# Expert rows added onto h by accumulating DMAs, and finished tokens normalised and stored inside the experts' stage

**Profiler page.** One profiled execution on the slowest core, in us unless ns is written; L12 is line 12 of the kernel. 1 busy time (PEld: TensorE's weight loads), 2 busy tenths in 40 slices (PEclk: granted clock), 3 DMA queues, 4 the chain that ended last, 5 costly groups with the idle time before them and its releaser, 6 DMA issues. The chain is left out here.

```text
span 2596.4 us, 47219 instructions
## 1 busy us (share of the span) xinstructions
PE 2165.6 (83%) x13933; PEld 1871.7 (72%) x13934; DVE 1481.4 (57%) x2589; ACT 1256.6 (48%) x2380; POOL 483.7 (19%) x428
## 2 busy tenths in 40 slices
PE   3999999999999948999999659899999999998000
PEld 3998899898899836788888547778777777876000
DVE  5675667776667755666666543434444344443667
ACT  5555555555555534455455334444544454453333
POOL 2000000000000011322222222222223223231553
PEclk9999999999999978999999869999999999999555
DMA  4100110100010125334334267766767566662998
GB/s 150 34 33 32 36 53 32 40 32 32 32 57 32 40 71 165 139 137 144 139 145 145 81 210 247 263 208 205 244 233 242 188 228 232 225 218 104 346 357 333
DMA packets 214814, 382.08 MB, mean 147 GB/s; under 512 B 29505, under 2 KB 146241, under 8 KB 214786
## 3 DMA queue, kind: packets, MB, share of 16 engines
q1 hardware_dynamic: 185826, 284.95, 31.3%
q0 software_dynamic: 24352, 80.02, 9.6%
q10 hardware_dynamic: 4608, 16.78, 1.6%
HBM read 263.68 MB, written 118.02 MB: 147 GB/s over the span
## 5 line engine op out<-in xcount | busy, mean ns | idle before, releaser
L106 PE MATMUL proj<-u_hi,w_lo 128*128 128x256 f32 x1792 | 524.2, 293 | 57.4 <-ACTq L422 28.4
L107 PE MATMUL proj<-u_lo,w_hi 128*128 128x256 f32 x1792 | 507.1, 283 | 0.0
L108 PE MATMUL proj<-u_hi,w_hi 128*128 128x256 f32 x1792 | 506.9, 283 | 0.0
L106 PEld LDWEIGHTS proj<-u_hi,w_lo 128*128 128x128 f32 x1792 | 343.4, 192 | 77.9 <-issue 53.4
L107 PEld LDWEIGHTS proj<-u_lo,w_hi 128*128 128x128 f32 x1792 | 343.7, 192 | 1.2
L108 PEld LDWEIGHTS proj<-u_hi,w_hi 128*128 128x128 f32 x1792 | 343.6, 192 | 0.0
L106 PE MATMUL gu<-gu_hi,x_lo 128*128 (+1 forms) x680 | 280.6, 413 | 10.0 <-DVE gu_lo L1536 6.9
L108 PE MATMUL gu<-gu_hi,x_hi 128*128 (+1 forms) x680 | 272.0, 400 | 0.0
L107 PE MATMUL gu<-gu_lo,x_hi 128*128 (+1 forms) x680 | 272.0, 400 | 0.0
L1384 POOL DMA_INDIRECT xg<-u_rows,idx x88 | 86.0, 978 | 622.6 <-DMA idx<-lists 604.7
L817 POOL MEMSET zeros<- 128x1056 int32 x1 | 1.0, 978 | 947.0 <-POOLq L114 947.0
(11 more groups left out here) (287 smaller groups left out, 4762.6 us busy)
## 6 DMA issues: line engine op xcount, KB each, us to landing
y_rows<-ys SPq DMA_DIRECT2D x84, 512.0 KB
gu_raw<-in_w_gate SPq DMA_DIRECT2D x32, 1024.0 KB, 5.6
gu_raw<-in_w_up SPq DMA_DIRECT2D x32, 1024.0 KB, 8.1
dn_raw<-in_w_down SPq DMA_DIRECT2D x32, 1024.0 KB, 10.1
xt<-in_x SPq DMA_DIRECT2D x34, 512.0 KB, 4.6
mt<-mixT SPq DMA_DIRECT2D x34, 512.0 KB, 4.5
x_tile<-in_x SPq DMA_DIRECT2D x34, 512.0 KB, 5.1
h_rows<-h_tile SPq DMA_DIRECT2D x32, 512.0 KB, 2.6
```

The lines of the kernel that those rows point to most:

```text
L106: pe.matmul(out, w_lo, x_hi, start=first, stop=False)
L107: pe.matmul(out, w_hi, x_lo, start=False, stop=False)
L108: return pe.matmul(out, w_hi, x_hi, start=False, stop=last)
```

**Timings so far.**

| what | value |
|---|---|
| time, median of 3 runs (lowest, highest) | 2603.64 us (2600.02, 2608.48) |
| span of the profiled execution | 2596.4 us |
| TensorE busy | 2165.6 us, 83% |
| VectorE busy | 1481.4 us, 57% |
| ScalarE busy | 1256.6 us, 48% |
| GpSimd busy | 483.7 us, 19% |
| DMA, read and written | 263.68 MB and 118.02 MB, mean 147 GB/s |
| expert blocks (results stored to y_rows) | 84 |
| expert changes (loads of a gate weight) | 32 |

**Reference program.**

```python
def hierarchical_moe(xt, w_group_router, w_expert_router, w_gate, w_up, w_down):
    ...                      # top-1 group, then top-2 experts in it: experts, tokens, weights
    xb = xt[row_tok].reshape(n_blocks, MOE_BLOCK, D)          # blocks of 128 rows of one expert
    def expert_block(args):
        xblk, e = args
        hid = jax.nn.silu(xblk @ w_gate[e]) * (xblk @ w_up[e])   # 1024 -> 2 x 256
        return hid @ w_down[e]                                   # 256 -> 1024
    y = yb.reshape(P, D) * row_w[:, None].astype(xt.dtype)
    return jnp.zeros_like(xt).at[row_tok].add(y)

h = h + mix @ w_out
h = h + hierarchical_moe(rms_norm(h, norm2_g), ...)
out = rms_norm(h, final_g)
```

**Patch.** The expert lists get seven more lists ("bins") and carry the token's weight beside its number. A token is also entered in the bin that tells after which expert its last row is added. In the experts' stage ScalarE and VectorE weight the result rows as they take them from PSUM, and GpSimd adds them onto the rows of h in DRAM with an indirect accumulating DMA. In the same loop each block also has room for one tile of finished tokens: GpSimd gathers it from h, ScalarE squares and sums, GpSimd takes the root (a power of -0.5), VectorE scales, and GpSimd scatters it to the output. The plan says in which block which tile is due; blocks with none go through the same steps with row numbers beyond the bound. Tiles that are not due before the last block are done in a short loop of four per turn behind it. The stage `combine` and y_rows are gone.

```diff
 NT = T // P
 LIST = T + P
+BINS_END = (7, 15, 23, 28, 29, 30, 31)
+BINS = len(BINS_END)
+NS = E + BINS + 1
...
                 step.wait(v)
                 chained(v.tensor_copy(slot[:, 0:TOP], ei[:, 0:TOP]))
-                step.step(v.tensor_scalar(hot[:, 0], iota_e[:], slot[:, 0:1], None, ALU.is_equal))
-                chained(v.tensor_scalar(hot[:, 1], iota_e[:], slot[:, 1:2], None, ALU.is_equal))
-                chosen_done.by(v.tensor_tensor(chosen[:], hot[:, 0], hot[:, 1], ALU.add))
+                chained(v.tensor_tensor(slot[:, 2:3], slot[:, 0:1], slot[:, 1:2], ALU.max))
+                chained(v.tensor_scalar(slot[:, 2:3], slot[:, 2:3], -float(BINS_END[GROUPS - 1]), 0.0, ALU.add, ALU.max))
+                chained(v.tensor_scalar(slot[:, 2:3], slot[:, 2:3], gif[:, 0:1], float(E), ALU.add, ALU.add))
+                chained(v.tensor_tensor(hot[:], iota_e[:].unsqueeze(1).to_broadcast([P, KEYS, NS]),
+                                        slot[:, 0:KEYS].unsqueeze(2).to_broadcast([P, KEYS, NS]), ALU.is_equal))
+                chained(v.tensor_tensor(sel[:, 0], hot[:, 0], hot[:, 1], ALU.add))
+                chosen_done.by(v.tensor_tensor(chosen[:], sel[:, 0], hot[:, 2], ALU.add))
...
+                step.step(v.tensor_tensor(sel[:], hot[:], rt[:, RANK:RANK + NS].unsqueeze(1)
+                                          .to_broadcast([P, KEYS, NS]), ALU.mult))
                 chained(v.tensor_tensor(seen[:], seen[:], chosen[:], ALU.add))
-                chained(v.tensor_reduce(slot[:, 2:4], sel[:], AX.X, ALU.add))
+                chained(v.tensor_reduce(slot[:, KEYS:2 * KEYS], sel[:], AX.X, ALU.add))
                 par = b % 2
-                chained(v.tensor_copy(slots[:, bass.ds(g * 2 + b, 1)].rearrange("p one n -> p (one n)"), slot[:])
-                        if not isinstance(g, int) else v.tensor_copy(slots[:, 2 * g + b], slot[:]))
...
+                chained(v.tensor_copy(entry[par][:, :, 0], tokf[:, par:par + 1].to_broadcast([P, KEYS])))
                 step.step(v.tensor_scalar(tokf[:, par:par + 1], tokf[:, par:par + 1], 2.0 * P, None, ALU.add))
-                slots_done.by(v.scalar_tensor_tensor(out=at[par][:], in0=slot[:, 0:2], scalar=float(LIST),
-                                                     in1=slot[:, 2:4], op0=ALU.mult, op1=ALU.add))
-
+                step.wait(v)
+                slots_done.by(v.scalar_tensor_tensor(out=at[par][:], in0=slot[:, 0:KEYS], scalar=float(LIST),
+                                                     in1=slot[:, KEYS:2 * KEYS], op0=ALU.mult, op1=ALU.add))
...
+            for n, e in enumerate(BINS_END):
+                step.step(v.tensor_scalar(ready_at[:, n:n + 1], end[:, e:e + 1], float(ADDS_OPEN), None, ALU.add))
+            BT = slice(E, E + BINS)
+            chained(v.tensor_tensor_scan(tile_end[:], nb[:, BT], zero[:, 0:BINS], 0.0, ALU.add, ALU.add))
+            chained(v.tensor_scalar(shift[:], nb[:, BT], -float(P), float(LIST), ALU.mult, ALU.add))
+            chained(v.tensor_scalar(due[:], step_no[:, 0:NBLK], ready_at[:, 0:1], nb[:, E:E + 1], ALU.is_ge, ALU.mult))
+            for n in range(1, BINS):
+                chained(v.tensor_scalar(part[:, 0:NBLK], step_no[:, 0:NBLK], ready_at[:, n:n + 1],
+                                        nb[:, E + n:E + n + 1], ALU.is_ge, ALU.mult))
+                chained(v.tensor_tensor(due[:], due[:], part[:, 0:NBLK], ALU.add))
+
+            chained(v.tensor_tensor_scan(got[:, 1:], one[:], due[:], 0.0, ALU.add, ALU.min))
+            chained(v.tensor_tensor(fresh[:], got[:, 1:], got[:, 0:NBLK], ALU.subtract))
...
-                        sp.sem_inc(begun.sem, 1)
+                        sp.sem_inc(begun, 1)
                         load_index(g * U + (b + U), b)
-                        for n in range(2):
-                            y_taken[n].wait(sp, g, b + 1)
-                        sp.sem_inc(begun.sem, 1)
-                        y_stored[b].by(sp.dma_start(y_blocks[g * U + b], ys[:, b]))
+                        y_added.wait(sp, g, b - 1)
+                        sp.sem_inc(begun, 1)
+                        load_slot(g, b)
+                        out_stored[b % 2].wait(sp, g, b // 2)
+                        sp.sem_inc(begun, 1)
+                        load_tile(g * U + b, cidx[b % 2][:], cidx_in[b % 2])
                         load = planned(sp, g * U + b, LOAD, 1)
                         with sp.If(load):
                             run = planned(sp, g * U + b, RUN, E - 4)
...
             def gather(b):
-                pool.sem_inc(begun.sem, 1)
-                gathered[b].by(pool.indirect_dma_start(xg[b][:], None, u_rows,
-                                                       bass.IndirectOffsetOnAxis(ap=idx[b][:, 0:1], axis=0)))
+                pool.sem_inc(begun, 1)
+                gathered[b].by(pool.indirect_dma_start(xg[b][:], None, u_rows, rows_of(idx[b]),
+                                                       bounds_check=T - 1, oob_is_err=False))
+
+            def gather_h(g, b):
+                q = b % 2
+                cidx_in[q].wait(pool, g, b // 2 + 1)
+                out_stored[q].wait(pool, g, b // 2)
+                y_added.wait(pool, g, b - 1)
+                pool.sem_inc(begun, 1)
+                h_in[q].by(pool.indirect_dma_start(hb[q][:], None, h_rows, rows_of(cidx[q]),
+                                                   bounds_check=T - 1, oob_is_err=False))
+
+            def root(total, squared, added, done, g, b):
+                squared.wait(pool, g, b + 1)
+                added.by(pool.tensor_tensor(total, total, eps[:], ALU.add))
+                added.wait(pool, g, b + 1)
+                done.by(pool.tensor_tensor(total, total, power[:], ALU.pow))
+
+            def store_out(g, b):
+                q = b % 2
+                h_scaled.wait(pool, g, b + 1)
+                pool.sem_inc(begun, 1)
+                out_stored[q].by(pool.indirect_dma_start(out, rows_of(cidx[q]), hb[q][:], None,
+                                                         bounds_check=T - 1, oob_is_err=False))
+
+            def add_y(g, b):
+                q = b % 2
+                for n in range(2):
+                    y_taken[n].wait(pool, g, b + 1)
+                y_added.wait(pool, g, b)
+                pool.sem_inc(begun, 1)
+                y_added.by(pool.indirect_dma_start(h_rows, rows_of(slot[q]), ys[:, q], None,
+                                                   compute_op=ALU.add))
...
+            for b in range(2):
+                y_added.by(pool.indirect_dma_start(h_rows, rows_of(spare), hb[b][:], None, compute_op=ALU.add))
+                y_added.wait(pool, 0, b - 1)
+            for s in (out_stored[0], out_stored[1], *t_stored):
+                s.by(pool.indirect_dma_start(out, rows_of(spare), hb[0][:], None, bounds_check=T - 1, oob_is_err=False))
             split_dn_lo(0, 0)
             n_iter = iterations(pool)
             with pool.Fori(0, NI) as g:
...
+                        gather_h(g, b)
                         split = planned(pool, g * U + b, SPLIT, 1)
                         with pool.If(split):
                             run = planned(pool, g * U + b, RUN, E - 1)
                             split_dn_lo(run + 1, pool.snap((run + 1) % 2, min_val=0, max_val=1))
+                        root(hss[:, b % 2:b % 2 + 1], h_squared, eps_added, rooted, g, b)
+                        store_out(g, b)
+                        add_y(g, b)
             for b in range(U):
                 pool.wait_ge(gathered[b].sem, n_iter * 16 + 16)
-                pool.sem_inc(begun.sem, 1)
+                pool.sem_inc(begun, 1)
+            pool.wait_ge(y_added.sem, n_iter * (16 * U) + 32)
+            pool.sem_inc(begun, 1)
+            n_tail = tail_turns(pool)
+            with pool.Fori(0, NTI) as t:
+                with pool.If(t < n_tail):
+                    for b in range(TAIL_U):
+                        tidx_in[b].wait(pool, t, 1)
+                        t_stored[b].wait(pool, t, 0)
+                        pool.sem_inc(begun, 1)
+                        t_in[b].by(pool.indirect_dma_start(xg[b][:], None, h_rows, rows_of(tidx[b]),
+                                                           bounds_check=T - 1, oob_is_err=False))
+                    for b in range(TAIL_U):
+                        root(tss[:, b:b + 1], t_squared, t_eps_added, t_rooted, t, b)
+                    for b in range(TAIL_U):
+                        t_scaled.wait(pool, t, b + 1)
+                        pool.sem_inc(begun, 1)
+                        t_stored[b].by(pool.indirect_dma_start(out, rows_of(tidx[b]), xg[b][:], None,
+                                                               bounds_check=T - 1, oob_is_err=False))
+                    pool.sem_inc(begun, 1)
 
...
             def take_y(g, b):
                 down_done.wait(a, g, 2 * b + 1)
-                y_stored[b].wait(a, g, 0)
```

(113 more changed lines are left out.)

295 lines of the change are left out of this document (126 added, 169 removed).

**Forecast.** TensorE limited the experts' stage before; afterwards a ring from block to block was to set the pace, mean 12.6 us for 84 blocks. 2604 - 156 + 218 = 2666 us; predicted 2660 us, range 2530 to 2790.

**Outcome.** The edit cost 20.5% of the run time.

The changed kernel takes 3134.16 us (median of 4 runs, 3131.98 to 3137.22) against 2605.36 us (2600.02 to 2608.48) before in the same runs: a ratio of 1.203 between the medians, and of 1.2047 as estimated from the single runs, with a 95% interval of 1.2025 to 1.2069. The forecast was 2660 us, 2530 to 2790: slower was right, the size was not. The profiled execution has a span of 3130.2 us against 2596.4, so 533.8 us are to be found.

What follows compares the result with a forecast made beforehand.

Steps and rivals of the forecast that it cites:

- Without the last stage 196 us go, 30 stay: Last stage, 2400 to 2596 us: its 196 us are removed, and tiles ending with the last experts keep 30 us.
- The tile work fits in busy time but forms a ring: Experts' stage: added work fits in busy time, but engines keeping their order link blocks; 84 blocks take 1058 us, 218 more.
- The ring is 10.5 us with no delay, 11.8 with some: Experts' stage, per block: add, gathers, landing of h, square, root, scaling and y take 10.5 us, or about 11.8 with queue delay.
- In blocks with an expert change about 14 us: Experts' stage, 32 blocks: GpSimd's two subtractions of 2.4 us stand inside the ring, behind ScalarE's splits, making about 14 us.
- blocks behind an expert change were taken for ordinary ones: Experts' stage: only the 32 blocks with an expert change were set apart, at about 14 us; others got about 11.8 us.
- my sum of 2666 us: Whole kernel: 2604 us, less 156 for the last stage, plus 218 for the experts' stage, gives 2666 us.
- 10 us for the longer plan and the fills: Outside the block loop: 10 us for the longer plan and the extra fills, counted against the last stage's gain.

**Why the direction was right and the size wrong.**

**The main cause.** The kernel became 529 us slower because the work on finished tiles of h closed a ring from block to block in engines that keep their order: GpSimd adds block b, gathers u, gathers the next tile of h, waits until it has landed and ScalarE has squared it, takes the root, waits for VectorE's scaling, stores the tile, and only then issues the next add. A block went from 10.15 to 17.5 us, 83 of them from 842.5 to 1454.6 us. Row numbers that came late stood in front of the gather of u, inside that ring. Four kernels show it. With the two small tables loaded two blocks ahead the changed kernel takes 3137.45 us, its 83 blocks 1460.7. With, on top, only the gather of the next tile moved ahead of the add, it takes 2891.81 us and 1212.1, with the same instructions in the loop. With the tile work out of the loop in place of that, the 83 blocks take 964.8 us (the kernel 2821.86), and with all row numbers loaded ahead too 806.5 us, 9.7 us a block (the kernel 2665.02). The adds are in the loop in all four.

**"Without the last stage 196 us go, 30 stay": right.** 197.4 us became 23.3, one turn of four tiles.

**"The tile work fits in busy time but forms a ring": right, and the reason for slower.** Each engine keeps its order, and the block's time followed the ring and no engine's busy time. Between 2200 and 2400 us TensorE's busy time fell from 186.7 to 125.3 us of 200, the granted clock from 0.99 to 0.80, between the two levels of 1.2 and 2.4 GHz; matmuls of the transposes of hid went from 272 to 394 ns, but behind a wait of several us for hid.

**"The ring is 10.5 us with no delay, 11.8 with some": mis-sized, and closed at the wrong place.** In blocks without an expert change in or before them it measured 14.7 us in the mean, and 13.4 in one that was followed step by step. There the landing of h came as predicted, 3.5 us behind the end of its issue. I had 2.9 us for three issues, but the add takes 1.6 and 0.3 us pass between any two: 4.3. Square, root and scaling took 3.4 us and not 2.7. And I had the next add wait for VectorE's copy of y, 1.3 us behind the scaling. y was ready by then; what stands there is the store of the tile, which I left out, 2.3 us from the end of the scaling to the add (0.9 to its start, 1.06 of issue, 0.3 to the add). Over all 53 blocks without an expert change the difference of 14.7 to 11.8 us is 154 us.

**"In blocks with an expert change about 14 us": nearly right.** 15.1 us, because GpSimd's two subtractions stand inside the ring; 30 x 1.1 = 33 us.

**The step that failed: blocks behind an expert change were taken for ordinary ones.** I gave them 11.8 us like the others, with nothing for a wait for row numbers. They took 22.2 us where ordinary ones took 14.7; 30 x 7.5 = 225 us, about half of the 468 us between my sum of 2666 us and the result. The next row numbers are asked for behind 3 MB of weights on the same queue, and 0.5 KB took 10.8 us. Two blocks behind an expert change had no weight load ahead of them, and took 16.6 and 13.7 us. The trace of before showed GpSimd waiting 604.7 us in all for those numbers, in front of its 88 gathers of u. There it cost little: the gather was four blocks ahead, GpSimd had little else that others waited for, and TensorE waited 58.2 us in all for gathered rows. I read that row as idle time of an engine off the path and didn't ask what it becomes once adds and tiles queue up behind that same gather. Loading all row numbers two blocks earlier brought the changed kernel to 3007.76 us, 130 less than with only the two small tables ahead; so 130 us of this are the place in the queue. The rest stayed, as a longer wait until h had landed and was squared (8.9 us against 4.2). That is the transfer of the weights beside the gather of h: in the two blocks without a weight load the same wait is 5.7 and 4.6 us, in the 28 others 7.8 to 11.5.

(The Trainium skill, "DMA: Bandwidth & Descriptors", section "Queues, rings and completion order", says that each DMA engine consumes the descriptors of one ring in order. The trace agrees: the small load was issued 2.3 us behind the last of the three weight loads and landed after 10.8 us, and such a weight load takes 12.6 us at the median.)

**"10 us for the longer plan and the fills": mis-sized.** The router stage grew by 57.8 us, the plan by 7.3, and the time from the start of the experts' stage to its first result by 29.4. There stand two adds to spare rows and six stores, all ahead of GpSimd's first subtraction: the second add waited 8.4 us for the first, and the first store 5.1 us. That is 95 us where 10 stood. The router's share lies in 32 tiles, 1.8 us each; which of its longer VectorE steps or its third scatter costs it was not tried. (These terms make 154 + 33 + 225 + 85 us, less 7 at the tail, so 490 against the 468 missed. My sum counted 84 blocks where 83 lie between first and last add, 13 us, and the spans compared here grew by 534 us where the times grew by 529.)

**Are the adds themselves the cause? No.** With a plain write in their place the kernel takes 3050.77 us (one run), 83 less of 529, which a ring shorter by the same parts explains. With the tile work out of the loop and the row numbers ahead, the adds are in it and a block takes 9.7 us, less than the 10.15 before.

Left open: whether another queue for the weights or for the small tables would give more than loading them earlier; it wasn't tried.

**What to carry to other kernels.**

Before work is moved into a loop to hide it, write down each engine's order in one turn and follow who waits for whom until the path comes back to its start; the sum of that ring, landings included, is the shortest turn, whatever the busy shares say. Idle time of an engine that is off the path is not free room: look at what it waits for, since everything put behind that wait inherits it (here 9.3 us in each of 30 blocks). And ask for what is needed ahead of a DMA's landing before the wait for the current block, not behind it: one call moved was worth 246 us.

**What was not expected of the hardware.**

Accumulating DMAs onto rows in DRAM, 512 KB each and each waiting for the one before, ran every 8 to 10 us beside weight loads. At 9.7 us a block TensorE was still busy for 197 us of 200 (the kernel of 2665.02 us), though an add took 8.1 us at the median to land and the last weight load of an expert 14.9, against 10.0 in the kernel before. About 8 us was as fast as they followed each other: with the tile work out of the loop GpSimd then waited some 4 us in front of an add for the one before to land. An indirect DMA whose row numbers are all beyond the bound still costs GpSimd its full issue: 1.06 us for the stores of the loop, the shortest and the median alike, and fewer than half of these 84 had a tile. To issue the add took 1.6 us against 0.99 us for the plain write of the same rows, and a gather behind it landed after 4.4 us against 3.4.
